# Norm roots on ScalarE, last down pieces by row tile, and steps half a piece later

**Trace summary.** How to read it: one execution, slowest core, us unless ns; L and a number is a source line. 1 busy time by engine, 2 the same in 40 slices (tenths; PEclk the granted TensorE clock), 3 DMA queues, 4 the chain that set the end, 5 groups by cost and what they waited for, 6 DMA issues and landing times.

```text
span 1232.5 us, 17031 instructions
## 1 busy us (share of the span) xinstructions
PE 1213.6 (98%) x6794; PEld 1060.3 (86%) x6794; DVE 887.9 (72%) x1036; ACT 630.7 (51%) x828; POOL 56.9 (5%) x71
## 2 busy tenths in 40 slices
PE   8999999999999999999999999999989999999997
PEld 6888888889888887888888888888879997988886
DVE  5577988787666676677988777666677767766665
ACT  5455577545434444555677445444458457544342
POOL 0000120001000000000310001000010000100000
PEclk9999999999999999999999999999999999999999
DMA  7664565565555556654655555556546334565662
GB/s 250 186 194 145 166 191 182 171 201 175 188 188 197 179 177 196 177 156 153 188 171 183 177 187 189 186 188 197 197 168 197 103 104 143 199 199 180 200 188 102
DMA packets 162956, 219.33 MB, mean 178 GB/s; under 512 B 5713, under 2 KB 134225, under 8 KB 162898
## 3 DMA queue, kind: packets, MB, share of 16 engines
q1 hardware_dynamic: 162898, 218.52, 55.2%
HBM read 217.46 MB, written 1.05 MB: 177 GB/s over the span
## 4 chain that ended last, share of the span: by engine, by line
PE 92%; ACT 3%; DVE 2%; DMA 1%; issue 1%; POOL 0%; POOLq 0%; DVEq 0%; SPq 0%; ACTq 0%
PE ps L537 91%; PE ps L572 1%; ACT w_hi L958 1%; DVE w_lo L1405 1%; DMA raw<-in_w_in_dram 1%; ACT junk L972 0%; DVE xs L1452 0%; DMA xs<-in_x_dram 0%; DVE hT L1412 0%; ACT hz L1156 0%; ACT htmp L1164 0%; POOL meansq L1380 0%; ACT htmp L1162 0%; DVE hq L1817 0%; ACT htmp L1166 0%
## 5 line engine op out<-in xcount | busy, mean ns | idle before, releaser
L1405 DVE TENSOR_TENSOR w_lo<-raw,w_hi 128x1024 fp32r<-128x1024 f32 x402 | 485.2, 1250 | 84.8 <-ACT w_hi L958 84.8
L958 ACT ACTIVATE w_hi<-raw 128x1024 fp32r<-128x1024 f32 x400 | 400.3, 1052 | 183.8 <-DMA raw<-in_w_up_dram 121.4
L537 PE MATMUL ps<-hT,w_hi 128*128 128x512 f32 (+1 forms) x1952 | 424.8, 364 | 3.3 <-DVE hT L1412 3.3
L537 PEld LDWEIGHTS ps<-hT,w_hi 128*128 128x128 f32 x1952 | 338.5, 189 | 58.0 <-DVE hT L1412 3.7
L537 PE MATMUL ps<-w_hi,uT 128*128 128x512 f32 x768 | 244.6, 390 | 0.0
L537 PE MATMUL ps<-hT,w_lo 128*128 128x256 f32 x1696 | 239.6, 283 | 0.0
L537 PEld LDWEIGHTS ps<-hT,w_lo 128*128 128x128 f32 x1696 | 225.1, 191 | 7.0
L964 ACT ACTIVATE carry<-ps 128x512 f32<-128x512 f32 x114 | 68.0, 596 | 277.2 <-PE ps L537 277.2
L537 PEld LDWEIGHTS ps<-w_hi,uT 128*128 128x128 f32 x768 | 144.3, 188 | 30.3 <-DVE uT L1412 1.2
L537 PE MATMUL ps<-w_lo,uT 128*128 128x512 f32 x384 | 149.9, 390 | 0.0
L537 PE MATMUL ps<-w_hi,hT 128*128 128x512 f32 (+1 forms) x480 | 140.9, 374 | 2.3 <-issue 1.3
(11 more groups left out here) (209 smaller groups left out, 937.4 us busy)
## 6 DMA issues: line engine op xcount, KB each, us to landing
raw<-in_w_in_dram SPq DMA_DIRECT2D x76, 1024.0 KB, 5.6
raw<-in_w_up_dram SPq DMA_DIRECT2D x48, 1024.0 KB, 5.3
raw<-in_w_down_dram SPq DMA_DIRECT2D x48, 1024.0 KB, 4.9
raw<-in_w_out_dram SPq DMA_DIRECT2D x12, 1024.0 KB, 5.0
raw<-in_p_sb_dram SPq DMA_DIRECT2D x8, 1024.0 KB, 5.1
raw<-in_p_ret_dram SPq DMA_DIRECT2D x8, 1024.0 KB, 4.9
xs<-in_x_dram SPq DMA_DIRECT2D x2, 512.0 KB, 6.2
raw<-in_w_in_dram SPq DMA_DIRECT2D x2, 512.0 KB, 5.1
```

What stands on the lines that cost most here:

```text
L537: return pe.matmul(o, lhsT, rhs, start=start, stop=stop)
L958: act.activation(w_hi[:, s, half], raw[:, s, half], ACT.Copy).then_inc(hi_ready, 1)
L1405: last = dve.tensor_tensor(w_lo[:, s, half], raw[:, s, half], w_hi[:, s, half].bitcast(F32), ALU.subtract)
```

**Old kernel.**

- median of 3 runs: 1236.15 us (1234.96 to 1238.78)
- profiled execution, its own time: 1234.32 us
- its span: 1232.5 us
- busy: TensorE, VectorE, ScalarE, GpSimd: 98%, 72%, 51%, 5%
- mean granted TensorE clock: 0.998
- TensorE busy in 455 to 478 us (layer junction): 21.66 of 23 us
- TensorE busy in 900 to 930 us (junction to the second block): 26.11 of 30 us
- TensorE busy in 930 to 965 us (first steps of the second block): 33.60 of 35 us
- TensorE busy in 965 to 1050 us (later steps): 84.31 of 85 us
- TensorE busy in 1215 to 1232.5 us (end): 11.34 of 17.5 us
- down products, 128 x 128 by 512: from start to start: 0.227 us (8 from 911.65 to 913.47 us)
- tile 1's root on GpSimd at the second block's start: 917.91 to 920.59 us
- ScalarE: one half piece to its high part; a one-column accumulator read: 1.05 us; 0.19 us

**Computes.**

```python
def first_block(...):
    for l in range(2):
        h = rmsnorm(x, g_mix[l])                  # eps 1e-6
        proj = h @ w_in[l]                        # 1024 x 8192, split in q, k, v, g, gates
        ... # retention (4 heads) and stick-breaking attention (8 heads)
        x = x + merged @ w_out[l]
        h = rmsnorm(x, g_mlp[l])
        x = x + square(relu(h @ w_up[l])) @ w_down[l]     # 1024 -> 4096 -> 1024
    return rmsnorm(x, g_final)

def second_block(...):                            # its input is the first block's output
    h = rms_norm(x, norm_mix_g[0])                # eps 1e-5
    u_pool, q_raw, f_raw, i_raw, g_raw = split(h @ w_in[0])
    ... # pooling mixer, and an HGRN2 recurrence of 6 heads in chunks of 64
    x = x + concat([y_pool, y_hgrn]) @ w_out[0]
    h2 = rms_norm(x, norm_mlp_g[0])
    x = x + square(relu(h2 @ w_up[0])) @ w_down[0]
    return rms_norm(x, final_norm_g)
```

**Patch.** Inverse roots for the norms leave GpSimd: ScalarE takes Ln with the mean as its bias, then Exp with scale -0.5. At the kernel's start a row is squared in one operation. The last three down pieces of each MLP go tile by tile instead of the last two; the turns of the next stage's tile 0 stand inside that stretch. In the second layer the first two pieces take all high products first. At both junctions VectorE's and ScalarE's order changes, with the second piece's conversion behind tile 0. In the second block the steps from the third diagonal to level 5 come half a piece later.

```diff
-        PAIR_SLOTS = {11: (("diag", 0),), 12: (("diag", 1),), 13: (("diag", 2), ("level", 0)), 14: (("level", 1),),
-                      15: (("level", 2),), 16: (("level", 3),), 17: (("level", 4),), 18: (("level", 5),),
+        PAIR_SLOTS = {11: (("diag", 0),), 12: (("diag", 1),), 14: (("diag", 2), ("level", 0)), 15: (("level", 1),),
+                      16: (("level", 2),), 17: (("level", 3),), 18: (("level", 4),), 19: (("level", 5),),
                       20: (("level", 6),), 21: (("cross", 0),), 22: (("out", 0),), 23: (("mean", 0),)}
...
-                down(piece + 29, Place(13, *stage), False, 1)
-
-                pe.wait_ge(u_lo, Place(15, *stage).count(1))
                 for t in range(TILES):
-                    for c in range(2):
-                        last = down_products(piece + 30, 0, t, c, False, False)
-                    if t == 1:
-                        last.then_inc(piece_used, 1)
-                    for c in range(2):
-                        last = down_products(piece + 31, 2, t, c, False, True)
-                        if (t, c) != BY_TILE[-1]:
-                            last.then_inc(down_full, 1)
-                last.then_inc(piece_used, 1)
+                    for j, slot in enumerate((1, 0, 2)):
+                        if t == 0:
+                            pe.wait_ge(u_lo, Place(13 + j, *stage).count(1))
+                        for c in range(2):
+                            if then and (t, j, c) == (1, 2, 0):
+                                turn_tile(then, 0, 0)
+                                turn_tile(then, 0, 1)
+                            last = down_products(piece + (29 + j), slot, t, c, False, j == 2)
+                            if j == 2 and (t, c) != BY_TILE[-1]:
+                                last.then_inc(down_full, 1)
+                        if t == 1:
+                            last.then_inc(piece_used, 1)
...
                             at_start = mixer_norm.count(0) * 4
                             pe.wait_ge(h_lo, at_start + 1)
-                            if L:
-                                products(0, 0, 0)
-                                products(0, 0, 1)
-                            else:
-                                first_tile(0)
+                            first_tile(0)
                             pe.wait_ge(h_lo, at_start + 2)
-                            if L:
-                                products(1, 0, 0)
-                            else:
-                                first_tile(1)
-                            turn_tile(mixer_norm, 1, 0)
-                            turn_tile(mixer_norm, 1, 1)
-                            if L:
-                                products(1, 0, 1)
+                            first_tile(1, turn_second if L else None)
+                            if not L:
+                                turn_second()
...
+            def inverse_root(n, t, bias):
+
+                c = slice(t, t + 1)
+                act.activation(rstd[:, c], sumsq[:, 2 * t + 1:2 * t + 2], ACT.Ln, bias=bias).then_inc(root_log, 1)
+                act.wait_ge(root_log, 2 * n + t + 1)
+                act.activation(rstd[:, c], rstd[:, c], ACT.Exp, scale=-0.5).then_inc(rstd_ready, 1)
...
                 if L:
+                    square_sum(mixer_norm, Place(L), 0, 0)
+                    square_sum(mixer_norm, Place(L), 0, 1)
+                    norm_root(L, Place(L), 0)
+                    turned_hi(mixer_norm, 0, 0)
+                    turned_hi(mixer_norm, 0, 1)
+                    square_sum(mixer_norm, Place(L), 1, 0)
                     convert(here + 1)
-                square_sum(mixer_norm, Place(L), 0, 0)
-                square_sum(mixer_norm, Place(L), 0, 1)
...
+                    square_sum(mixer_norm, Place(L), 1, 1)
+                    norm_root(L, Place(L), 1)
...
-            for c in range(2):
-                square_sum(Place(4), Place(2), 0, c)
-                wide_square(0, c)
-            convert(Place(first + 1))
-            turned_hi(Place(4), 0, 0)
-            turned_hi(Place(4), 0, 1)
-            for c in range(2):
-                square_sum(Place(4), Place(2), 1, c)
-                wide_square(1, c)
...
+            for t in range(TILES):
+                square_sum(Place(4), Place(2), t, 0)
+                wide_square(t, 0)
+                if t:
+                    convert(Place(first + 1))
+                square_sum(Place(4), Place(2), t, 1)
+                wide_inverse(t)
+                if t == 0:
+                    turned_hi(Place(4), 0, 0)
+                    turned_hi(Place(4), 0, 1)
...
                     row(0, 1)
-                    convert(here + 1)
                     norm_rows(Place(L), 0)
-                    row(1, 0)
                     turned_lo(mixer_norm, 0, 0)
                     turned_lo(mixer_norm, 0, 1)
+                    row(1, 0)
                     row(1, 1)
+                    convert(here + 1, (0,))
                     norm_rows(Place(L), 1)
+                    convert(here + 1, (1,))
...
             wide_rows(0)
-            wide_sum(1, 0)
             turned_lo(Place(4), 0, 0)
             turned_lo(Place(4), 0, 1)
+            wide_sum(1, 0)
             wide_sum(1, 1)
```

More of the change, by code:

```diff
@@ L260, in build @@
         mean_ready = sem("mean_ready")
-        rstd_ready = sem("rstd_ready")
+        rstd_ready, root_log, wide_bias, wide_log, wide_root = (
+            sem(n) for n in ("rstd_ready", "root_log", "wide_bias", "wide_log", "wide_root"))
         h_ready = sem("h_ready")
@@ L626, in down, with mlp @@
                 last.then_inc(piece_used, 1)
-            def mlp(n, stage, piece, use):
+            def mlp(n, stage, piece, use, then=None):
                 turn_tile(n, 1, 0)
@@ L691, in _ @@
                 mixer_norm = Place(0, (L, 2))
-                turn_tile(mixer_norm, 0, 0)
-                turn_tile(mixer_norm, 0, 1)
                 if not L:
+                    turn_tile(mixer_norm, 0, 0)
+                    turn_tile(mixer_norm, 0, 1)
                     for _ in range(2):
@@ L770, in products, with first_tile @@
                             return last
-                        def first_tile(j):
+                        def first_tile(j, between=None):
                             s, o = (piece + j).slot(SLOTS), ps[:, 2 * use.slot(2), :]
@@ L778, in first_tile @@
                                 mm(o, hT[:, 4 * j + kk, T:T + P], hi, False, False)
+                            if between:
+                                between()
                             pe.wait_ge(lo_ready, (piece + j).count(1))
@@ L787, in _, with turn_second @@
                             pe.wait_ge(h_lo, at_start + 1)
-                            if L:
-                                products(0, 0, 0)
-                                products(0, 0, 1)
-                            else:
-                                first_tile(0)
-                            pe.wait_ge(h_lo, at_start + 2)
-                            if L:
-                                products(1, 0, 0)
-                            else:
-                                first_tile(1)
-                            turn_tile(mixer_norm, 1, 0)
-                            turn_tile(mixer_norm, 1, 1)
-                            if L:
-                                products(1, 0, 1)
+                            def turn_second():
+                                turn_tile(mixer_norm, 1, 0)
+                                turn_tile(mixer_norm, 1, 1)
+                            first_tile(0)
+                            pe.wait_ge(h_lo, at_start + 2)
+                            first_tile(1, turn_second if L else None)
+                            if not L:
+                                turn_second()
                             pe.wait_ge(h_lo, at_start + 3)
@@ L830, in _ @@
                 mlp(Place(1, (L, 2)), ((L, FF_PAIRS),), Place(MIX_PIECES, (L, LAYER_PIECES)),
-                    Place(MIX_USES, (L, LAYER_USES)))
+                    Place(MIX_USES, (L, LAYER_USES)), Place(2 * L + 2))
             first, use0 = DEPTH * LAYER_PIECES, DEPTH * LAYER_USES
-            turn_tile(Place(4), 0, 0)
-            turn_tile(Place(4), 0, 1)
             def turn_other():
@@ L973, in square_sum, with norm_root, first_root @@
                                accum_out=sumsq[:, 2 * t + c:2 * t + c + 1]).then_inc(sq_ready, 1)
+            def inverse_root(n, t, bias):
[3 more added lines that the diff above has]
+                act.activation(rstd[:, c], rstd[:, c], ACT.Exp, scale=-0.5).then_inc(rstd_ready, 1)
+            def norm_root(n, m, t):
+                act.wait_ge(sq_ready, m.count(0) * 4 + 2 * (t + 1))
+                act.wait_ge(mean_ready, m.count(0) * 2 + (t + 1))
+                inverse_root(n, t, meansq[:, t:t + 1])
+            def first_root(t):
+                act.wait_ge(x_ready, 2 * (t + 1))
+                if t:
+                    act.wait_ge(sq_ready, 2)
```

(103 more changed lines are left out.)

**Outcome.** The edit hardly moved the run time (-0.45%).

The changed kernel took 1229.18 us (median of 5 runs, 1228.62 to 1230.30) against 1234.96 us for the kernel before, timed beside it. The ratio is 0.9955, 95% interval 0.9945 to 0.9966: 5.6 us faster (4.2 to 6.8). That is 0.32 us under the low end of the forecast range and well past the 3.15 us of the forecast sum. The forecast was counted from 1236.15 us, the median of three runs; the five runs above give 1234.96 us, 1.19 us less. One run of the experiments, of the changed kernel with its steps put back, took 1335.96 us at a mean granted clock of 0.85 and is left out of its ratio as a slow one.

A forecast was written before the change was run, and what follows sets the result against it. The prediction took the kernel as bound by TensorE, busy 1213.6 us of a 1232.5 us span, with only the other 19 us to win. Gains of 0.9 + 0.7 + 0.9 + 0.35 + 0.3 made 3.15 us, so 1233.0 us, range 1229.5 to 1236.3.

The forecast's parts named there:

- five terms: Over the whole kernel: gains of 0.9, 0.7, 0.9, 0.35 and 0.3 us, summing to 3.15 us.
- the second block's steps: Last diagonal step in the second block: its 1.18 us wait for a SiLU product shrinks, 0.9 us back.
- the junction between the two layers: Between the layers: tile 0's turns fit inside the down stretch, removing most of TensorE's 1.34 us wait; 0.9 us back.
- the crowded steps behind: Second block, behind the last diagonal step: crowding loses the rest of the 1.18 us wait, leaving 0.9 us.
- The loss set against it: Layer junction: second piece's slot freed only 24 products before the end, its 2.1 us conversion between tile 1's squares.
- The second block's junction: Junction to the second block: the first wait, 1.71 us, goes, but a 2.1 us conversion enters tile 1's chain; net 0.7 us.
- End and start: Kernel's two ends: two one-column ScalarE operations replace the last GpSimd root, saving 0.35 us; another 0.3 us at the start.
- The danger named: Both junctions: late-freed pieces land late, ScalarE waits ahead of tile 1's roots, each junction loses 2.5 us; 1241 us.

**Why the prediction was wrong.**

The direction was right and the time was not: 1233.0 us with a range from 1229.5 us was forecast, 1229.18 us measured. Of the 3.8 us between them, 1.2 us is the starting point: the forecast subtracted its gain from 1236.15 us, the median of three runs, and five runs of the same kernel gave 1234.96 us. The other 2.6 us is the gain itself. The step that failed is its sizing: 3.15 us were expected of five terms, and the traces show some 4.7 to 5.05 us over the whole span (a stretch of slow clock set aside), the runs 5.6 us (4.2 to 6.8). The two largest misses are the second block's steps, 0.9 us forecast and 1.85 us measured, and the junction between the two layers, 0.9 us forecast and 1.47 us measured.

**The main cause of the measured 5.6 us** is that waits of TensorE at the two junctions and at one step of the second block went away, with its products unchanged. Three parts share it. Moving the steps alone by half a piece gives 1.85 us (0.7 to 3.0; 1.8 us by the traces). Moving the roots alone to ScalarE gives 2.6 us (1.4 to 3.8; 2.1 us by the traces). What is left, about 1.2 us, goes to the new order at the junctions: the last three down pieces by tile, with the turns of tile 0 among them, and the other engines' order. That last figure is a remainder, uncertain by some 2 us; no kernel was run with the new order alone, nor one that isolates the high products first in the second layer. The order does carry the rest: with the turns alone put behind the down products the changed kernel loses 6.3 us and is at 1.0006 of the kernel before.

**The second block's steps, forecast 0.9 us: mis-sized by half.** The prediction took the one recorded wait of 1.18 us and subtracted a loss for the crowded steps behind. From the second diagonal step to the cross step the kernel before takes 45.57 us and the changed kernel 43.72 us, 1.85 us less, and the kernel before with the steps alone moved 43.80 us. The loss did not come: levels 5, 6 and cross follow each other half a piece apart without a wait. And there was more than the bracketed wait to win. Before, 1.46 us lay between the start of the last product ahead of the third diagonal step and that step (962.50 and 963.96 us); after, 0.12 us (963.64 and 963.76 us). From the step to level 0 it was 1.23 us (965.19 us) and is 0.90 us (964.66 us). These two stretches give 1.67 of the 1.85 us. The bracket shows less because idle time is counted from the modelled end of the product before. This was the largest error of the sum.

**The layer junction, forecast 0.9 us: 1.47 us measured.** The turns fitted inside the down products as said, and the wait of 1.34 us went entirely. The loss set against it, ScalarE's conversion of the second piece between tile 1's two squares, cost nothing. The piece's data had landed (the conversion runs at 463.15 us, right behind the first square), and TensorE asks for the piece only at 465.60 us. With all roots back on GpSimd a wait of 0.43 us for that piece's low part does appear, so the margin was thin, and it is the shorter root that keeps it.

**The second block's junction, forecast 0.7 us: 0.96 us measured.** Right in mechanism on both sides: the first wait, 1.71 us, went, and the conversion now in tile 1's chain makes a wait of its own, 0.95 us.

**End and start, forecast 0.35 and 0.3 us: 0.5 us at the end, nothing clear at the start.** The end follows from VectorE's wait of 1.10 us for the root becoming 0.62 us. At the start the first turns come earlier with the root on ScalarE (7.52 to 7.88 us in five kernels, 8.08 to 8.48 us in the three with it on GpSimd). But tile 1's first product stands at 18.68 to 19.82 us against 18.95 to 19.87 us, so no gain is shown there.

**A term that the sum lacked.** What is won ahead of the second diagonal step is in part waited for there. TensorE waits 0.22 us at it in the kernel before, 0.69 us with the roots alone moved and 0.61 us in the changed kernel with its steps put back.

**The roots were under-priced as a whole.** The prediction gave them 0.65 us at the two ends and a part of the 0.7 us; alone they are worth 2.6 us. It missed two things. A shorter root frees the VectorE queue behind it, which took the layer junction's wait from 1.34 to 1.02 us with the order unchanged. And a root's price on GpSimd depends on what VectorE does meanwhile: the root at the end, 0.94 us with VectorE at rest, was the cheap case, and at the second block's start one add of the root took 1.16 us in place of 0.30 us.

**The danger named, that the loads of pieces land late at both junctions and the kernel takes 1241 us, did not come.** TensorE's waits name ScalarE's conversion once, for 0.95 us, and the load that it converts had landed.

**What to carry to other kernels.**

When a matrix product ends in a row norm that the next product needs, finish one row tile some pieces early and put its transposes inside the other tile's products; then order the other engines' queues for it, because in that order late transposes cost more than their own delay (6.3 us were lost over two junctions when they moved back by 12 products, some 2.7 us). Size a half-piece shift of a dependent step by the stretch between two milestones, not by the bracketed wait alone. Count a gain from the median of enough runs: three runs here put the starting point 1.2 us too high. Keep the one-column arithmetic of a critical chain off GpSimd while VectorE runs instructions with two SBUF inputs (1.16 us for an add instead of 0.30 us here).

**What the runs showed of the hardware.**

**GpSimd waits for VectorE.** An add of one column on GpSimd took 0.30 us at the end of the kernel before (1228.01 us) and 1.16 us at 910.20 us. The timeline of the kernel before, VectorE and GpSimd at the second block's start:

```profile
909.99 1.29 DVE L1727 TENSOR_TENSOR htok<-wide,gain 128x512 f32<-128x512 f32 x2
...
910.20 1.16 POOL L1380 TENSOR_SCALAR meansq<-sumsq 128x1 f32<-128x1 f32 x1 [164.12 <-ACT junk L972]
...
917.70 1.29 DVE L1727 TENSOR_TENSOR htok<-wide,gain 128x512 f32<-128x512 f32 x2
...
917.91 1.16 POOL L1380 TENSOR_SCALAR meansq<-sumsq 128x1 f32<-128x1 f32 x1 [4.46 <-ACT junk L972]
```

Both adds end (911.36 and 919.07 us) within 0.1 us of VectorE's pair of two-input products (911.28 and 918.99 us). With the roots put back on GpSimd in the changed kernel the add of tile 1 came after such a pair had ended, and took 0.30 us (917.54 us). It is not the idle time before: at 1222.65 us of the kernel before, after 164.09 us of idling and with VectorE at rest, it took 0.30 us. Nor does just any work of VectorE do it: in the changed kernel a one-column instruction took 0.19 us inside a VectorE instruction that reads one of its inputs from PSUM (`ps`, the memory where TensorE's products are summed):

```profile
912.83 0.74 DVE L1491 SCALAR_TENSOR_TENSOR xs<-ps,row_scale,xs 128x512 f32<-128x512 f32 x1
...
913.02 0.19 POOL L1418 TENSOR_SCALAR row_bias<-sumsq 128x1 f32<-128x1 f32 x1 [4.14 <-ACT junk L967]
```

The wait does not always last to the end of such a run of VectorE. With the roots alone moved an add that began at 459.14 us, some 1.0 us into two two-input instructions (458.11 us, 2.35 us for both), took 0.27 us.

The Trainium skill, page "GPSIMD Engine Reference", section "Specifications", says that GpSimd's SBUF interface is shared with VectorE and contended by its instructions with two SBUF inputs; the rows agree. A one-column operation of ScalarE with a one-column bias took 0.29 us inside such a pair of VectorE (906.80 us in the changed kernel) and 0.29 us with VectorE at rest (1224.40 us).

**The clock's dip is not tied to the kernel alone.** At the second block's junction the granted clock fell to about half in the profiled executions of the changed kernel, of the kernel before with the steps alone moved and of the changed kernel with the roots put back on GpSimd (0.50, 0.50 and 0.56 in the worst two microseconds). It stayed at 1.00 in the changed kernel with its steps put back, which does the same work up to there and idles 0.94, 0.59 and 1.57 us against 0.95, 0.60 and 1.57 us. It also stayed at 1.00 with the turns behind the down products, where TensorE idled more (busy 12.41 of the 18 us from 912 us). The Trainium skill, page "TensorE: Matmul & The Clock Gate", section "What's actually happening", has the chip in the low state by default, released by activity, and calls the number of slow products at a kernel's start "run-variable"; in these traces such a spread shows in the middle of a kernel, where 16 products took 3.62 us instead of 2.18 us. A profile that holds such a dip also hides waits behind it: the changed kernel's second diagonal step shows none, while with the steps put back, at full clock, the same step waits 0.61 us.
